# Gate weights scaled on another engine, and four transfers asked for at other points, between the up and the down pass of a decoder layer

## The edit

It does four things. The eight scalings of `w_gate` leave GpSimd's steps j = 14 to 21 and stand on VectorE behind tile 0's cast. `w_proj` and the first two embedding tiles are asked for by GpSimd at step (3, 20) instead of behind the last step, the third one behind the last step. The sync engine asks for tile 0's transpose before `load_h(2)` instead of after `load_h(3)`, and waits until it has landed before it asks for `load_h(3)`, `load_h(4)` and the six `load_g`. The buffers lie in another order in SBUF, so that those loaded early fall on free memory.

```diff
-    y_h, y_hb, y_ht = M.ring(D, F32, 5), M.ring(D, BF16, 2), M.ring(D, BF16, 3)
-    y_h = [y_h[k] for k in (3, 0, 1, 2, 4)]
-    y_tg, y_pt, y_st = M.ring(512, F32, 3), M.ring(256, BF16, 3), M.ring(8, F32, 8)
+    y_h, y_pt = M.ring(D, F32, 2), M.ring(256, BF16, 3)
+    y_pt = [y_pt[k] for k in (1, 2, 0)]
+    y_st = M.ring(8, F32, 8)
+    y_h += M.ring(D, F32, 3)
+    y_h = [y_h[k] for k in (2, 0, 1, 3, 4)]
+    y_hb, y_ht, y_tg = M.ring(D, BF16, 2), M.ring(D, BF16, 3), M.ring(512, F32, 3)
...
+    def load_pt(e, n):
+        u, i = TL[n]
+        e.dma_start(out=y_pt[n % 3], in_=r2(psT if u == "s" else ppT[u * 4 + i])).then_inc(ld_pt[n % 3], 16)
...
 # pool_up_pass
-            if q == 3 and j >= 14:
-                k = j - 14
-                if k == 0:
-                    e.wait_ge(*w_value(44))
-                e.tensor_scalar(out=w_gate_v[:, k, :], in0=w_gate_v[:, k, :], scalar1=nwc(k), scalar2=None,
-                                op0=ALU.mult).then_inc(pool_gw, 1)
+            if (q, j) == (3, 20):
+                e.wait_ge(pe_up, UN[3, 19, 1] + 1)
+                load_w(45, w_proj_v, w_pp)
+                for n in range(2):
+                    load_pt(e, n)
             if (q, j) == (3, 5):
                 e.wait_ge(pe_up, UN[3, 3, 1] + 1)
                 load_w(44, w_gate_v, w_pg)
         e.wait_ge(pe_up, UN[3, NJ - 1, 1] + 1)
-        load_w(45, w_proj_v, w_pp)
+        load_pt(e, 2)
...
 # pe_down, gate(0)
-                    e.wait_ge(pool_gw, 8)
-                    e.wait_ge(dve_gw, 1)
+                    e.wait_ge(dve_gw, 9)
...
 # dve_down
         cast(0)
+        e.wait_ge(*w_value(44))
+        for k in range(8):
+            e.tensor_scalar(out=w_gate_v[:, k, :], in0=w_gate_v[:, k, :], scalar1=nwc(k), scalar2=None,
+                            op0=ALU.mult).then_inc(dve_gw, 1)
         e.wait_ge(*w_value(45))
         e.tensor_scalar(out=w_proj, in0=w_proj, scalar1=0.5, scalar2=None, op0=ALU.mult).then_inc(dve_gw, 1)
...
 # pool_down
-        e.wait_ge(pool_g, len(UP))
-        for n in range(3):
-            load_pt(n)
         rstd(0)
...
 # sp_down
+        transpose(0)
         load_h(e, 2)
+        e.wait_ge(ld_ht[0], LD_HT + 16)
         load_h(e, 3)
-        transpose(0)
         load_h(e, 4)
         for b in range(6):
             load_g(e, 1, b)
```

More of the change, by code:

```diff
@@ L4257, in s_part @@
         return ps[u_bank(n)][:, a * P:(a + 1) * P].rearrange("p (s l) -> p s l", l=LS)[:, :, lo:hi]
+    TL = [(u, i) for u in ("s", 0, 1, 2, 3) for i in range(TILES[u])]
+    def load_pt(e, n):
+        u, i = TL[n]
+        e.dma_start(out=y_pt[n % 3], in_=r2(psT if u == "s" else ppT[u * 4 + i])).then_inc(ld_pt[n % 3], 16)
     def pe_up_pass(e):
@@ L4494, in sp_up_pass @@
                 e.dma_start(out=o_cp, in_=r_tl[1]).then_inc(st_o[1], 16)
-    TL = [(u, i) for u in ("s", 0, 1, 2, 3) for i in range(TILES[u])]
     H_STORE = {s[1:]: n for s, n in RN.items()}
@@ L4961, in pool_down @@
     def pool_down(e):
-        def load_pt(n):
-            u, i = TL[n]
-            e.dma_start(out=y_pt[n % 3], in_=r2(psT if u == "s" else ppT[u * 4 + i])).then_inc(ld_pt[n % 3], 16)
         def rstd(n):
@@ L4979, in gated @@
             if m + 3 < NT:
-                load_pt(m + 3)
+                load_pt(e, m + 3)
         def end(m):
```

## What the kernel has to compute

```python
ff, conv_new = conv_ffn(rmsnorm(h, norm_ffn_w), w_up, conv_w, conv_b, w_down, s_conv)
h = h + ff
h = h + sigmoid(rmsnorm(h, norm_ple_w) @ w_ple_gate) * (p @ w_ple_proj)   # p: 256 wide
y = rmsnorm(h, final_norm_w)
```

## Baseline

| | |
|---|---|
| time, median of 3 | 1060.35 us (1058.24 to 1063.19) |
| the profiled execution | 1060.61 us |
| its span, slowest core (core 2) | 1059.1 us |
| spans of the 8 cores | 1051.9 to 1059.1 us |
| PE, DVE, ACT, POOL busy | 96%, 69%, 50%, 46% |
| mean granted TensorE clock, core 2 | 0.991 |
| the same from 830 to 842 us and from 842 to 850 us | 0.82 and 0.62 |
| DMA busy share from 830 to 842 us | all of it |

### One profiled run, no edit

How to read it: one execution, slowest core, us unless ns; L and a number is a source line. 1 busy time by engine, 2 the same in 40 slices (tenths; PEclk the granted TensorE clock), 3 DMA queues, 4 the chain that set the end, 5 groups by cost and what they waited for, 6 DMA issues and landing times.

```text
span 1059.1 us, 18931 instructions; the slowest of 8 cores (1051.9 to 1059.1 us)
## 1 busy us (share of the span) xinstructions
PE 1011.7 (96%) x5533; PEld 485.1 (46%) x5533; DVE 735.4 (69%) x1173; ACT 529.5 (50%) x1061; POOL 489.8 (46%) x637
## 2 busy tenths in 40 slices
PE   5899999999999999999999999999999799999995
PEld 1344564445444446444444445555444244444442
DVE  4777869676445555544988788888888486666665
ACT  3678688764223232222666667777665022222224
POOL 2435647573445533421543454654439434334443
PEclk9999999999999999999999999999999899999998
DMA  9962263569998978929981315931274936574432
GB/s 178 208 153 99 73 192 126 122 113 179 250 229 256 252 164 176 245 47 225 183 177 41 70 41 99 172 81 41 87 166 155 221 95 180 139 201 131 112 85 70
DMA packets 78915, 154.51 MB, mean 146 GB/s; under 512 B 40032, under 2 KB 46560, under 8 KB 75104
## 3 DMA queue, kind: packets, MB, share of 16 engines
q1 hardware_dynamic: 69168, 115.49, 37.5%
q0 software_dynamic: 9648, 37.82, 22.5%
HBM read 129.46 MB, written 50.90 MB: 170 GB/s over the span
## 4 chain that ended last, share of the span: by engine, by line
PE 68%; DMA 9%; issue 7%; POOL 6%; DVE 6%; ACT 3%; SPq 1%; DVEq 0%; POOLq 0%; ACTq 0%
PE bank L4283 26%; PE bank L3879 9%; PE bank L4597 7%; PE bank L4571 5%; PE bank L3961 4%; DMA d_ob<-arena 4%; PE bank L4279 2%; DVE arena L4784 2%; PE bank L4578 1%; DMA arena<-w_fq 1%; DMA arena<-d_x 1%; DMA arena<-w_pp 1%; POOL arena L4426 1%; DMA arena<-c_late 1%; PE bank L4592 1%
## 5 line engine op out<-in xcount | busy, mean ns | idle before, releaser
L4283 PE MATMUL bank<-arena 128*128 128x512 bf16 x1408 | 307.8, 379 | 1.1 <-DMA arena<-d_x 0.9
L4283 PEld LDWEIGHTS bank<-arena 128*128 128x128 bf16 x1408 | 136.7, 98 | 162.5 <-issue 2.0
L4426 POOL TENSOR_TENSOR arena<-arena 128x512 bf16<-128x512 f32 x88 | 113.1, 1285 | 149.9 <-ACT arena L4293 149.9
L4309 ACT ACTIVATE arena<-bank,arena 128x512 f32<-128x512 f32 x176 | 135.5, 775 | 71.1 <-PE bank L4283 70.1
L4342 DVE SCALAR_TENSOR_TENSOR arena<-bank,arena 128x511 f32<-128x511 f32 x176 | 131.0, 745 | 45.1 <-ACT arena L4311 45.1
L3879 PE MATMUL bank<-arena 128*128 128x512 bf16 (+1 forms) x768 | 137.6, 339 | 1.2 <-DMA arena<-d_xn 1.2
L4349 DVE SCALAR_TENSOR_TENSOR arena<-bank,arena 128x510 f32<-128x510 f32 x176 | 127.8, 740 | 0.0
L4597 PE MATMUL bank<-arena 128*128 128x512 bf16 x539 | 119.7, 379 | 0.9 <-DVE arena L4784 0.2
L3879 PEld LDWEIGHTS bank<-arena 128*128 128x128 bf16 x768 | 66.8, 98 | 68.7 <-issue 1.6
L4597 PEld LDWEIGHTS bank<-arena 128*128 128x128 bf16 x539 | 52.3, 98 | 65.8 <-issue 3.7
L4977 POOL TENSOR_TENSOR arena<-arena 128x512 f32<-128x512 f32 x30 | 37.9, 1266 | 78.1 <-DVE arena L4796 78.1
(11 more groups left out here) (1554 smaller groups left out, 1690.5 us busy)
## 6 DMA issues: line engine op xcount, KB each, us to landing
arena<-w_up POOLq DMA_DIRECT2D x22, 512.0 KB, 11.2
d_g<-arena SPq DMA_DIRECT2D x20, 512.0 KB, 2.9
arena<-d_g SPq DMA_DIRECT2D x20, 512.0 KB, 10.1
arena<-w_in POOLq DMA_DIRECT2D x8, 1024.0 KB, 21.8
arena<-xp SPq DMA_DIRECT2D x16, 512.0 KB, 10.0
d_h<-arena SPq DMA_DIRECT2D x16, 512.0 KB, 6.8
arena<-d_h SPq DMA_DIRECT2D x16, 512.0 KB, 5.7
y_p<-arena SPq DMA_DIRECT2D x15, 512.0 KB, 3.9
```

What stands on the lines that cost most here:

```text
L4283: r = e.matmul(b, wv[:, k, a * P:(a + 1) * P], x2v[q % 2][:, k, :], start=k == 0, stop=k == 7)
L4309: e.activation(out=y[:, a * 512:(a + 1) * 512], in_=b, func=AF.Identity, scale=cwc(2, c), bias=cbc(c))
L4426: e.tensor_tensor(out=r_g[t4 % 2][:, (j % 4) * 512:(j % 4 + 1) * 512], in0=y[:, 0:512], in1=y[:, 512:1024], op=ALU.mult).then_inc(pool_g, 1)
```

## A guess before measuring

It took TensorE to bound the up and down passes on the slowest core, with one wait bounding it at the change; 7.7 + 2.7 = 10.4 us, less perhaps 1 us, gave 1050.8 us, 8 in 10 between 1047.0 and 1056.0.

## Measured

New time over old: 0.988, so faster.

| | before | after |
|---|---|---|
| time, median | 1060.35 us | 1048.2 us (1046.57 to 1048.4, 4 runs) |
| ratio to before, measured side by side | | 0.988, 95% interval 0.9849 to 0.9911 |
| span of the slowest core | 1059.1 us | 1046.7 us (core 3) |
| spans of the 8 cores | 1051.9 to 1059.1 us | 1041.3 to 1046.7 us |
| mean granted clock, slowest core | 0.991 | 0.996 |

The change made the kernel 1.2% faster. Executions in which one die ran at a visibly lower clock are left out of all numbers here.

A forecast was written before the change was run, and what follows sets the result against it.

The forecast's parts named there:

- TensorE idles 7.7 us before tile 0's gate: Slowest core, 834.84 to 842.54 us: TensorE idle 7.7 us until VectorE's halving of the projection weights at 841.59.
- A second wait, the transpose: Before tile 0's gate: transposed sample tile can land 13.0 us after its request instead of 3.1, at about 841.7 us.
- The weights go out behind an earlier multiply: Projection weights asked for behind the multiply at 819.50 to 820.76 us land by 833.3 even at the old length.
- Eight scalings cost VectorE 2.8 us: VectorE, behind the cast ending at 827.8 us: scalings 2.8 us, halving 0.7 us, done at 831.5.
- The first gate matmuls ran slow: First gate and projection matmuls, 842.54 to 849.54 us: 7.0 us against 4.3 at full speed, 2.7 us to gain.
- The sum, 10.4 us less perhaps 1 us: Whole gain: 7.7 us idle plus 2.7 us slow matmuls, less perhaps 1 us for late transpose or later loads.
- The way to the other side: Transpose still takes 13 us, lands at 841; held loads delay next transpose and first pairs: 1062 us; slower 0.04.

## Afterwards

### Why the prediction was right

**The main cause.** The projection weights' request and the stores and loads behind it came late because GpSimd was late, and GpSimd was late because it scaled the gate's weights in the last eight steps of the up pass. A scaling took 2.85 us beside a multiply of 1.27 us, which made its step 4.06 us where TensorE's is 3.45, so GpSimd fell behind and reached the request 13.3 us after the end of the up pass. With the scaling alone moved to VectorE, requests and transpose at their old points (and the buffers in their new order), it gets there after 4.8 us, and the ratio to the kernel before is 0.9875 (0.9859 to 0.9892), that of the whole change, 0.988 (0.9849 to 0.9911), within the noise. The stretch from the end of the up pass to the second run of down products, behind the sample tile's gate, fell from 33.6 to 23.6 us in the mean of the cores, against 23.3 with the whole change.

Taking the scaling off GpSimd is enough, but it is not the only way to the gain. With the scaling left on GpSimd, the early request and the early transpose together brought the stretch to 24.4 us and the ratio to 0.9899 (0.9856 to 0.9941, two executions). Of the 10.3 us that the whole change takes off the stretch, the moved scaling alone gives 9.9, the early request alone 5.8 (one execution), the early transpose alone 5.1, and these two together 9.1. The parts are two ways round one late engine, and their gains do not add.

Step by step:

- *TensorE idles 7.7 us before tile 0's gate, and what ends the wait is the halving of the projection weights, asked for at 828.94 us.* Right. With the whole change TensorE has no idle time there on any core; with the weights asked for as late as before and only the transpose moved ahead, it still idled 2.5 to 5.2 us for the halving and the kernel took 1057.8 us (ratio 0.9948).
- *A second wait, the transpose, hides behind the first, at about 841.7 us.* Right for the kernel before: on core 4 it was the one that ended last (4.9 us idle). The prediction left open what makes it late. It goes back to the same scaling: the sync engine stores GpSimd's last product before it goes on to two loads and the transpose, so a late GpSimd crowds all of them together with the weights' load. With the scaling moved and nothing else, the two loads went out nearly 6 us ahead of the transpose instead of 1.0, it landed 5.4 to 8.6 us after its request, and TensorE waited for it on two cores, 1.5 and 0.7 us; with the early request as well it landed in 3.2 to 7.6 us and cost 0.5 us on one core.
- *The weights go out behind an earlier multiply and land by 833.3.* Right (they landed at 825.4, 10.1 us after the request), but this is not what the gain needed. The prediction put the earlier point in the program first and added that GpSimd comes there earlier without its scalings; it is the second that counted. With their request back at its old point, and the other two parts kept, they landed 11.4 to 12.4 us behind the end of the up pass and TensorE did not idle; ratio 0.9885 (0.9854 to 0.9916).
- *Eight scalings cost VectorE 2.8 us, all done at 831.5 us.* Its own terms add up to 831.3 (827.8 + 2.8 + 0.7). The scalings took 3.25 us together, 0.48 us for one. With the halving VectorE is done 15.4 us behind the end of the up pass and TensorE is ready at 19.0, so the size of this term was worth nothing.
- *The first gate matmuls ran slow because of the idle time: 7.0 us instead of 4.3.* Right: 4.31 us after, on all cores. On the slowest core before, the granted clock stood at the lower of its two levels (0.5, 1.2 GHz) from 837.8 us, in the idle time, to 848.0, in the gate's matmuls; that makes the 0.62 from 842 to 850 us. After, it was 1.00 (2.4 GHz) from 820 to 850 us.
- *The sum, 10.4 us less perhaps 1 us.* The stretch gave 10.55 us between the two slowest cores and 10.3 us in the mean. The allowance of 1 us for a late transpose or for loads in the way of the next one was the term that missed; it was worth nothing: the transpose landed in 3.1 us on seven cores and 4.0 on one, and behind the stretch both kernels take 209.5 to 209.7 us.
- *1050.8 us.* Measured 1048.2, 2.6 us lower, inside the range of 1047.0 to 1056.0. (1060.35 less 9.4 is 1050.95.) One microsecond is that allowance. The rest is not the change's doing, as far as the traces show: the slowest core before ended its up pass at 815.7 us, the slowest after at 813.8. Over the profiled executions of all kernels a core ended it anywhere from 807.7 to 817.6 us, and the mean of the eight cores was 811.6 to 813.0 us in the four kernels with the scaling on GpSimd and 811.5 to 812.7 in the four without. The ratio's interval, 9.4 to 16.0 us, holds the 10.3 us of the stretch.
- *The way to the other side, a transpose of 13 us that holds the loads back, 1062 us.* It did not come about in any kernel with the transpose ahead of the loads: it landed in 3.1 to 4.0 us.

**Why transfers in flight together mattered.** Before the change the transpose took 9.7 to 13.3 us to land and the weights 8.3 to 15.2. The requests of core 2 before, all within 7.5 us:

```profile
827.77 0.86 SPq L4520 DMA_DIRECT2D arena<-d_h  x2
828.73 1.23 SPq L5033 DMA_TRANSPOSE arena<-arena  x1
828.94 0.61 POOL L4415 DMA_DIRECT2D arena<-w_pp  x1
...
830.05 0.68 SPq L4520 DMA_DIRECT2D arena<-d_h  x1
...
830.88 4.42 SPq L4514 DMA_DIRECT2D arena<-d_g  x6
```

With the transpose asked for ahead of the loads, most of them held back until it had landed, it took 3.1 us, and the weights 7.3 to 10.1 us though asked for at the same late point. With the weights asked for early instead, and the two loads of residuals still 1.0 us ahead of the transpose, it took 5.5 to 7.2 us. So the weights' load, with the embedding tiles' loads that go out behind it, was the larger part of what made the transpose late. The Trainium skill, DMA: Bandwidth & Descriptors, section "Issuing engines are not separate DMA queues", says that transfers started by different engines run on the same 16 DMA engines and interleave. By that, a request from GpSimd and one from the sync engine lengthen each other; the traces agree, with these numbers.

**Why the scaling costs more on GpSimd than its own time.** Two engines slowed each other here. GpSimd's last multiply took 2.61 us beside VectorE's sum of the down weights, and 1.26 us in the changed kernel, where it ends before that sum begins; VectorE's cast took 1.22 us beside the last scaling and 0.69 after; its four-column addition took 1.17 us beside a multiply and 0.15 after. The lines of the kernel before, core 3:

```profile
817.55 1.26 POOL L4426 TENSOR_TENSOR arena<-arena 128x512 bf16<-128x512 f32 x1
817.66 1.17 DVE L4356 TENSOR_TENSOR arena<-arena 128x4 f32<-128x4 f32 x1
...
820.01 3.08 DVE L4806 TENSOR_TENSOR arena<-arena 128x5632 bf16<-128x5632 bf16 x1
821.61 2.61 POOL L4426 TENSOR_TENSOR arena<-arena 128x512 bf16<-128x512 f32 x1
...
824.21 2.83 POOL L4453 TENSOR_SCALAR arena<-arena 128x1024 bf16<-128x1024 bf16 x1
824.64 1.22 DVE L4790 CAST arena<-arena 128x1024 bf16<-128x1024 f32 x1
```

The last multiply starts 1.5 us before the sum ends and ends 1.1 us behind it, nearly its full length alone: it ran hardly at all while the sum was running. The addition starts 0.1 us behind a multiply and ends with it. The Trainium skill, SBUF — State Buffer, section "SBUF: two separate sides", describes a port pair that GpSimd and certain VectorE operations take from each other as a whole, "an exclusive lock, not a bandwidth split", which goes for the whole instruction to the one that starts first. These two pairs agree with it, and others do not, so here the measurement decides. The cast (824.64 to 825.86) starts behind the scaling (824.21 to 827.04) and ends well ahead of it. And with the scaling on GpSimd and the other two parts kept, a scaling started 0.5 us ahead of a sum of VectorE and took 6.18 us instead of 2.85, while the sum took its usual 3.08: the one that started first was the one held up.

It is also a reason why the early request alone gained less. Its three issues (1.7 us) pushed a scaling against a VectorE sum, and it took 5.38 us. GpSimd's last product was ready 13.7 us behind the end of the up pass instead of 10.5, and the transpose, which goes out behind its store, was asked for at 15.7 to 15.9 us instead of 12.5 to 13.1. With the scaling left on GpSimd and the transpose in its old place TensorE idled 2.5 to 4.4 us for the transpose, and the kernel took 1054.7 us (one execution; 1060.6 for the kernel before beside it).

### What to carry to other kernels

When an engine waits for a transfer, look first at why it was asked for late: the issuing engine's other work may be the cause, and taking that work off moves every request and store behind it at once, with no request put at another point. Here a request moved ahead in the program helped less while the same engine still had the work to do, since the issues themselves delayed that work and what hung on it; it took the transpose moved ahead as well to come near. Where two waits end within a microsecond of each other, as those for the weights and the transpose did on the slowest core here, ask for a common cause before mending each by itself. And when several changes are made at once, try each alone and each left out: leaving one out cost at most 1.1 us of the 10.3 here, which by itself would have made each of them look nearly worthless.

### What the runs showed of the hardware

- The same product of 128 x 1024 bf16 values by one scalar per partition takes 2.85 us on GpSimd and 0.48 us on VectorE. In spite of eight operations more, VectorE's total did not grow: 735.4 us before, 733.4 after. Part of that is its four-column additions: late in the up pass's last quarter, where the scalings had made GpSimd's multiplies late, several took 0.6 to 1.18 us, most of them beside such a multiply, and there none took over 0.17 after.
- What the slow matmuls behind an idle time cost was not in proportion to it. With the transpose alone moved ahead, core 0 idled 2.62 us and core 2 4.70 us before the same 20 matmuls; they took 4.31 us on core 0, where the granted clock stayed 1.00, and 6.00 on core 2, where it was 0.72 over them. Nor did the longer idle time always cost more: with the early request alone core 1 idled 3.47 us and kept a clock of 1.00 (4.31 us), core 2 idled 3.06 us and had 0.72 (6.00 us). These are core 0's lines with the transpose alone moved ahead:

```profile
830.98 1.89 PE L4571 MATMUL bank<-arena 128*128 128x512 bf16 x8 [2.62 <-DVE arena L4837]
833.14 1.89 PE L4571 MATMUL bank<-arena 128*128 128x512 bf16 x8
835.29 9.66 PE L4592 MATMUL bank<-arena 128*128 128x512 bf16 x44
```
